# Reordering the token mixer of a two-layer encoder: index scores and selection early, gate columns through DRAM

## The chip, the cores and the metric

One core of one Trainium2 chip runs the whole program in one launch. The metric is the device time of that program in microseconds (us), the median of several runs. Lower is better.

## The reference, cut to what matters

Two layers work on 528 tokens (16 learned meta tokens ahead of 512 frames) of 1024 features. The part that the change touches is the first half of a layer:

```python
xn = rmsnorm(h, mix_norm_g[layer])
proj = xn @ w_in[layer]
(hq, hf, hi, hg, aq, ak, av, iq, ik, iw, gate_a, gate_b) = jnp.split(proj, offsets, axis=-1)
y_a = hgrn2_mixer(hq, hf, hi, hg, lower_bounds[layer], hgrn_norm_g[layer])
y_b = dsa_mixer(aq, ak, av, iq, ik, iw, idx_k_norm_g[layer], cos_a, sin_a, cos_i, sin_i, topk)
merged = (jax.nn.sigmoid(gate_a) * (y_a @ w_branch_hgrn[layer])
          + jax.nn.sigmoid(gate_b) * (y_b @ w_branch_dsa[layer]))
h = h + merged @ w_out[layer]
```

`hgrn2_mixer` is a gated linear recurrence with 4 heads of 128, then a norm per head and a swish output gate. `dsa_mixer` scores every query against the keys with 8 small index heads (`sum_h w * relu(q_idx . k_idx)`), keeps the 132 best keys of each query under a chunk-causal mask, and does softmax attention with 8 heads over 2 key heads on those. The two gates `gate_a` and `gate_b` are 1024 columns each. The second half of a layer, a mixture of 32 experts of which two are used per token, is not touched.

## The kernel before, in words

The 528 tokens lie in five tiles: 16 tokens and four times 128. Everything is float32. A projection is made from three products of rounded parts (high by high, high by low, low by high), so each piece of a weight needs a high part, which ACT writes (`high_part`, L1486), and a low part, which POOL subtracts (`low_part`, L1754), both by quarters of 128 columns. The weights come in chunks of 512 columns through two slots (`CHUNKS`; a chunk's load waits for the last job of the chunk two before it). There is one buffer for the high parts of nearly all chunks, so the high part of a quarter has to wait until TensorE has used the same quarter of the chunk before (`HIGH_AFTER`).

The order of the work is written out by hand. `plan_jobs` lists the TensorE jobs of a layer; job n uses quarter n mod 4 of PSUM, takes it when job n-4 has been read out, and every engine walks the same list with its own share of the work. Jobs of one kind: `k3`, `k2`, `k1` are the index and attention columns of the projection, `hi`, `hf`, `hq`, `hg` the recurrence's, `ga` and `gb` the 16 blocks of 128 gate columns, eight of each, 48 matmuls a block. `it` and `at` are transposes, `ix` the index scores (8 heads for each of the tiles 1 to 4), `lv` the 4x8 levels of the recurrence's products within a tile, `kt`, `su`, `ot` its state and output, `on` the norm, `wa` and `wb` the two branch products, `qk`, `pt`, `pv` the attention, `wo` the output product.

The order of jobs before the change: `k3 k2 k1 hi`, then `it` and `at` of each tile, `hf`, `hq`, the index scores of tile 1, the 32 levels with one index score behind every second (tiles 2 and 3), the index scores of tile 4, the state, `hg`, `on`, `ga` 0 to 7, `wa` 0 to 7, the attention in ten groups (a tile and a key head each), `gb` 0 to 7, `wb`, `wo`.

A level with products goes round four engines: VectorE (DVE) subtracts (`differences`, L1107 and L1108), ACT takes the exponential (`level_exp`, L1549), POOL multiplies (L1792 and L1793), TensorE multiplies (L665 to L676), DVE takes the result out (`take_level`). Two buffers alternate: the differences of product m+2 wait for POOL's product m. An index score is read by ACT (relu, L1544, two buffers) and added up by DVE (L1090). DVE's gate mathematics of one head of `hf` is `gate_in` and `gate_out` (L1057 to L1072), with three activations on ACT between (L1532 to L1534). The selection is 17 rounds of eight maxima and their replacement on DVE (L1217, L1222), and it stands in DVE's list behind the state, with `hgrn_output` (L1192 to L1194) after seven rounds.

ACT applies the sigmoid to each `ga` block right out of PSUM (L1599), DVE multiplies the `wa` block by it (`gated`, L1203). The `gb` blocks follow the attention because their sigmoids overwrite the softmax buffer (L1635). ACT splits the attention's output (`yh`, L1642), POOL makes its low part (L1806), and for each of eight columns of `wb` DVE multiplies by the gate (L1276), adds (L1278) and, once ACT has made the high part (L1648), subtracts it (`merged_low`, L1271). SyncE issues all the weights' DMAs in one list. In the first layer only, POOL also issues four DMAs of 1 MB (L1779) that clear rows in DRAM out of the buffer `AT`; DVE waits for them before the levels, as these write `AT`.

## Time and profile before

| | us |
|---|---|
| median of 3 runs | 2030.24 (2028.77 to 2033.95) |
| the profiled execution, its own time | 2032.07 |
| its span, first to last instruction | 2030.4 |
| TensorE (PE) busy | 1575.7 (78%) |
| DVE, ACT, POOL busy | 754.5, 543.2, 472.7 |
| mean granted TensorE clock | 0.845 of full speed |

The span holds two layers of about equal length. In the first, the projection of the mixer starts at 44.6 us, the output product `wo` at 585.5 and ends at 643.1, and the experts run from about 700 to 990. In the second the projection starts at 1046.6 and `wo` at 1584.1. A window of the trace is given in us from the span's start. [...]

### The profile page before, as it was taken

The numbers are of one execution on the slowest core, as the hardware profiler recorded it, in microseconds if no ns is written. First come the engines' busy times: TensorE is split into PE (matmuls) and PEld (weight loads), VectorE is DVE, ScalarE is ACT, GpSimd is POOL, SyncE is SP. The second block draws the span as 40 slices with busy tenths as digits, with TensorE's granted clock in tenths as the row PEclk, the third lists the DMA queues.
The fourth block names the chain that finished last, engine by engine and source line by source line (L and its number), as shares of the span: only waits on it lengthen the run. The fifth ranks groups of instructions, "written<-read, shape, count | busy, mean of one in ns | idle before, by whom it ended". The sixth has DMA issues, their size and how long they took to land.

```text
span 2030.4 us, 31814 instructions
## 1 busy us (share of the span) xinstructions
PE 1575.7 (78%) x11236; PEld 1193.3 (59%) x11236; DVE 754.5 (37%) x1772; ACT 543.2 (27%) x988; POOL 472.7 (23%) x349
## 2 busy tenths in 40 slices
PE   2998569967998597777459976799689986978771
PEld 2778349944976454444247863698379674545440
DVE  3018777944041311101241287696432223110103
ACT  3235432235221021111222444330543120111111
POOL 5312642100440010010143236230105101110002
PEclk9999559969998599989779975699589976999995
DMA  4224001210144199999832120011105343999995
GB/s 155 83 83 166 2 1 43 84 42 1 66 178 182 64 354 377 385 383 379 287 115 75 51 84 2 1 64 63 42 1 191 115 167 118 370 383 383 385 394 172
DMA packets 90628, 329.47 MB, mean 162 GB/s; under 512 B 10832, under 2 KB 11216, under 8 KB 73600
## 3 DMA queue, kind: packets, MB, share of 16 engines
q1 hardware_dynamic: 67536, 267.89, 35.2%
q0 software_dynamic: 9344, 33.95, 5.2%
q10 hardware_dynamic: 13616, 25.90, 3.6%
q8 instruction: 78, 1.28, 0.3%
q14 instruction: 54, 0.44, 0.1%
HBM read 296.00 MB, written 31.72 MB: 161 GB/s over the span
## 4 chain that ended last, share of the span: by engine, by line
PE 44%; issue 16%; SPq 15%; DMA 10%; DVE 8%; POOL 4%; ACT 3%; ACTq 0%; DVEq 0%; POOLq 0%
PE ps L585 14%; PE ps L608 12%; SPq L482 10%; SPq L487 4%; PE ps L850 4%; DMA gu_ring<-w_expert_up 3%; PE ps L595 3%; DMA r<-w_expert_up 3%; POOL gate_up_low L1754 2%; PE ps L776 2%; PE ps L871 2%; DMA r<-yrow,sidx 1%; PE ps L808 1%; PE ps L769 1%; PE ps L752 1%
## 5 line engine op out<-in xcount | busy, mean ns | idle before, releaser
L1754 POOL TENSOR_TENSOR gate_up_low<-gu_ring,chunk_high_a 128x1024 fp32r<-128x1024 f32 x80 | 193.1, 2434 | 531.6 <-ACT chunk_high_a L1486 531.6
L608 PE MATMUL ps<-x_high,gate_up_low 128*128 128x264 f32 (+1 forms) x928 | 265.5, 286 | 0.0
L608 PE MATMUL ps<-x_high,chunk_high_a 128*128 128x264 f32 x896 | 255.7, 285 | 3.5 <-POOL gate_up_low L1754 3.2
L608 PE MATMUL ps<-x_low,chunk_high_a 128*128 128x264 f32 x896 | 254.4, 284 | 0.0
L1817 POOL DMA_INDIRECT r<-xrow,idx x64 | 57.0, 890 | 663.0 <-PE ps L839 445.8
L608 PEld LDWEIGHTS ps<-x_high,gate_up_low 128*128 128x128 f32 (+1 forms) x928 | 173.4, 187 | 0.7
L850 PE MATMUL ps<-gu_ring,r 128*64 128x256 f32 x1024 | 131.3, 414 | 54.2 <-DMA gu_ring<-w_expert_up 52.9
L608 PEld LDWEIGHTS ps<-x_high,chunk_high_a 128*128 128x128 f32 x896 | 168.3, 188 | 5.4 <-issue 5.4
L608 PEld LDWEIGHTS ps<-x_low,chunk_high_a 128*128 128x128 f32 x896 | 168.5, 188 | 0.0
L585 PE MATMUL ps<-gate_up_low,x_high 128*128 128x512 f32 (+1 forms) x400 | 159.1, 398 | 0.0
L1388 DVE COPY r<-ps 128x512 f32<-128x512 f32 x64 | 44.2, 691 | 298.3 <-PE ps L839 298.3
L850 PEld LDWEIGHTS ps<-gu_ring,r 128*64 128x64 f32 x1024 | 88.2, 149 | 90.0 <-issue 66.8
L585 PE MATMUL ps<-chunk_high_a,x_high 128*128 128x512 f32 (+1 forms) x240 | 96.5, 402 | 8.7 <-DVE merged_low L1271 8.7
L1668 ACT ACTIVATE r<-ps 128x256 f32<-128x256 f32 x64 | 24.5, 383 | 294.3 <-PE ps L850 294.3
L569 PE MATMUL ps<-tables,pr 128*128 128x128 f32 (+1 forms) x160 | 32.0, 371 | 91.6 <-DVE pr L990 90.0
L1394 DVE TENSOR_TENSOR r<-ps,r 128x128 f32<-128x128 f32 x64 | 18.6, 291 | 222.0 <-ACT r L1673 222.0
L1486 ACT ACTIVATE chunk_high_a<-gu_ring 128x1024 fp32r<-128x1024 f32 x80 | 81.5, 1048 | 33.7 <-DMA gu_ring<-w_in 20.5
L850 PE MATMUL ps<-r 128*64 128x256 f32 x512 | 66.8, 419 | 23.6 <-DMA r<-w_expert_up 23.6
L652 PE MATMUL ps<-r 32*128 32x264 f32 (+3 forms) x160 | 68.8, 686 | 20.6 <-ACT ptb L1544 20.1
L569 PEld LDWEIGHTS ps<-tables,pr 128*128 128x128 f32 (+1 forms) x160 | 28.1, 216 | 95.6 <-issue 95.3
L850 PE MATMUL ps<-expert,r 128*64 128x256 f32 x512 | 68.7, 428 | 19.8 <-DMA expert<-w_expert_up 17.8
L585 PEld LDWEIGHTS ps<-gate_up_low,x_high 128*128 128x128 f32 (+1 forms) x400 | 68.1, 170 | 24.8 <-issue 2.0
(295 smaller groups left out, 3094.3 us busy)
## 6 DMA issues: line engine op xcount, KB each, us to landing
gu_ring<-w_in SPq DMA_DIRECT2D x20, 2048.0 KB, 8.3
gu_ring<-w_expert_gate SPq DMA_DIRECT2D x32, 1024.0 KB, 28.4
gu_ring<-w_expert_up SPq DMA_DIRECT2D x32, 1024.0 KB, 27.8
dn_ring<-w_expert_down SPq DMA_DIRECT2D x32, 1024.0 KB, 27.8
expert<-w_expert_gate SPq DMA_DIRECT2D x16, 1024.0 KB, 28.1
expert<-w_expert_up SPq DMA_DIRECT2D x16, 1024.0 KB, 27.2
expert<-w_expert_down SPq DMA_DIRECT2D x16, 1024.0 KB, 28.2
r<-w_expert_gate SPq DMA_DIRECT2D x16, 1024.0 KB, 28.6
```

What stands on the lines that cost most here:

```text
L482: sp.dma_start(wgu[b][:, m, :, :], a[name][bass.ds((L * NE + e) * D, D), :].rearrange("(p c) f -> p c f", p=P)).then_inc(sem[f"wg{b}"], 16)
L487: sp.dma_start(wdn[b], a["w_expert_down"][bass.ds((L * NE + e) * FF, FF), :].rearrange("(j p) n -> p j n", p=P)).then_inc(sem[f"wd{b}"], 16)
L569: last = tr(s[:, c * P:c * P + TS[i]], xn[0:TS[i], i % 2, c:D:KC], ident[0:TS[i], 0:TS[i]])
L585: last = mm(s[0:TS[i], 0:n], x[:, c, T0[i]:T0[i] + TS[i]], w[:, c, :], start=c == 0 and k == 0, stop=c == KC - 1 and k == 2)
L595: last = mm(o[:, lo:hi], lhs(c), rhs(c, lo, hi), start=c == 0, stop=c == nk - 1)
L608: last = mm(o[:, lo:hi], w[:, c, quarter(name, j)], x[:, c, lo:hi], start=c == 0 and k == 0, stop=c == KC - 1 and k == 2)
L652: last = mm(o[0:TS[i], lo:hi], ixT[r:r + 32, hd // 4, T0[i]:T0[i] + TS[i]], ixT[r:r + 32, 2, lo:hi], start=True, stop=True, tile_position= ...
L850: last = mm(slab(1)[m * SLOTS:(m + 1) * SLOTS, u * 512:u * 512 + FF], xT[:, u, c, :], wgu[b][:, m, c, :], start=c == 0, stop=c == KC - 1, ...
L1388: V.tensor_copy(xT[:, u, :, :].rearrange("p c s -> p (c s)"), slab(0)[:, u * 512:(u + 1) * 512]).then_inc(sem["x_ready"], 1)
L1486: A(high[:, :, cols], w[:, :, cols], ACT.Copy).then_inc(sem["part_high"], 1)
L1754: G.tensor_tensor(low[:, :, cols], w[:, :, cols], high[:, :, cols].bitcast(F32), ALU.subtract).then_inc(sem["part_low"], 1)
L1817: pool.indirect_dma_start(xg[0:SLOTS, e % 2, :], None, xrow, bass.IndirectOffsetOnAxis(ap=idx[:, e:e + 1], axis=0)).then_inc(sem[f"xg{e % ...
```

## The change

It does six things, in each layer.

1. The order of jobs becomes: `k3 k2 k1`, `it` of all tiles, then `hi` of tile 0, the index scores of tile 1, `hi` 1, `at` of all tiles, the scores of tile 2, `hi` 2, the scores of tile 3, `hi` 3 and 4, the scores of tile 4 (`index_order`). The index part of the rotary embedding now comes before the attention part on DVE.
2. `hf`, `hq` and then the gate blocks 0 to 3 follow. DVE does the gate mathematics of the four heads and rounds 0 to 8 of the selection in turn. ACT copies `hf` out of PSUM before DVE reads it.
3. The 32 levels follow without index scores. Behind the levels 2, 7, 12, 17, 22 and 27 stands one gate block each (4 to 9), on TensorE, ACT and POOL alike (`level_order`). DVE does a selection round behind every fourth level. The gate blocks 10 and 11 come behind the last level.
4. A gate block is no longer passed through the sigmoid at once: ACT copies it from PSUM to a row of SBUF and issues a DMA of it to a buffer in DRAM (`gate_out`). Behind the attention four DMAs of 1.08 MB bring the gates back, ACT applies four sigmoids over four blocks each, and DVE multiplies `wa` by its gate only then.
5. `hg` is placed between the recurrence's last outputs. In the attention each group gets one more TensorE job in front of its transposes: the gate blocks 12 to 15, then `wa` 0 to 5; `wa` 6 and 7 follow the attention. DVE does `hgrn_output` there and copies `wa` out.
6. The first expert's weights are loaded behind `wb` in place of behind the attention. POOL's low parts up to `ga1` now stand ahead of the four clearing DMAs of the first layer.

```diff
-CHUNKS = ["k3", "k2", "k1", "hi", "hf", "hq", "hg", "ga0", "ga1", "wa", "gb0", "gb1", "wb", "wo0", "wo1"]
-SPLIT = ["k3", "k2", "k1", "hi", "hf", "hq", "hg", "ga0", "ga1", "gb0", "gb1", "wb", "wo0", "wo1"]
+CHUNKS = ["k3", "k2", "k1", "hi", "hf", "hq", "ga0", "ga1", "gb0", "hg", "gb1", "wa", "wb", "wo0", "wo1"]
+SPLIT = ["k3", "k2", "k1", "hi", "hf", "hq", "ga0", "ga1", "gb0", "hg", "gb1", "wb", "wo0", "wo1"]
 UNITS = {u: n for n, u in enumerate((c, q) for c in SPLIT for q in range(1 if c == "k3" else 4))}
 HIGH_AFTER = {**{("hi", q): ("k2", NT - 1) for q in range(4)}, **{("hf", q): ("hi", NT - 1) for q in range(4)},
-              **{("hq", q): ("hf", q) for q in range(4)}, **{("hg", q): ("hq", q) for q in range(4)},
-              **{("ga0", q): ("hg", q) for q in range(4)}, **{("ga1", q): ("ga", q) for q in range(4)},
-              **{("gb0", q): ("ga", 4 + q) for q in range(4)}, **{("gb1", q): ("gb", q) for q in range(4)}, **{("wo0", q): ("gb", 4 + q) for q in range(4)},
+              **{("hq", q): ("hf", q) for q in range(4)}, **{("ga0", q): ("hq", q) for q in range(4)},
+              **{("ga1", q): ("ga", q) for q in range(4)}, **{("gb0", q): ("ga", 4 + q) for q in range(4)},
+              **{("hg", q): ("gb", q) for q in range(4)}, **{("gb1", q): ("hg", q) for q in range(4)},
+              **{("wo0", q): ("gb", 4 + q) for q in range(4)},
               **{("wb", q): ("qk", NT - 1, AH - 1) for q in range(4)},
               **{("wo1", q): ("wb", 7) for q in range(4)}}
+GATES = [("ga", c) for c in range(8)] + [("gb", c) for c in range(8)]
+SLOT3 = 12
...
-def mixed_jobs():
+def index_order():
+    yield ("hi", 0, 0)
+    for i in range(1, NT - 1):
+        for h in range(IH):
+            yield ("ix", i, h)
+        yield ("hi", i, 0)
+        if i == 1:
+            for k in range(NT):
+                yield ("at", k, 0)
+    yield ("hi", NT - 1, 0)
+    for h in range(IH):
+        yield ("ix", NT - 1, h)
+def level_order():
     for m in range(HH * LEVELS):
         yield ("lv", m // LEVELS, m % LEVELS)
-        if m % 2:
-            yield ("ix", 2 + m // 2 // IH, m // 2 % IH)
+        if m % 5 == 2 and m < 30:
+            yield (*GATES[4 + m // 5], 4 + m // 5)
+FILL = GATES[SLOT3:] + [("wa", c) for c in range(8)]
...
-    for c in ("k1", "hi"):
-        last[c] = add(*[(c, i) for i in range(NT)])
-    add(*[(n, i) for i in range(NT) for n in ("it", "at")])
+    last["k1"] = add(*[("k1", i) for i in range(NT)])
+    add(*[("it", i) for i in range(NT)])
+    for kind, m, n in index_order():
+        add((kind, m, n) if kind == "ix" else (kind, m))
     for c in ("hf", "hq"):
         last[c] = add(*[(c, j) for j in range(HH)])
-    add(*[("ix", 1, h) for h in range(IH)])
-    add(*mixed_jobs())
-    add(*[("ix", NT - 1, h) for h in range(IH)])
+    add(*GATES[0:4])
+    for kind, m, n in level_order():
+        add((kind, m, n) if kind == "lv" else (kind, m))
+    add(*GATES[10:12])
     for j in range(NT - 1):
         add(("kt", j), ("su", j))
+        if 0 < j < NT - 2:
+            add(("ot", j - 1))
+    for j in range(HH):
         if j > 0:
-            add(("ot", j - 1))
-    add(("ot", NT - 2), ("ot", NT - 1))
-    last["hg"] = add(*[("hg", j) for j in range(HH)])
+            add(("ot", j + 1))
+        add(("hg", j))
     add(*[("on", h) for h in range(HH)])
-    last["ga0"] = add(*[("ga", c) for c in range(4)])
-    last["ga1"] = add(*[("ga", c) for c in range(4, 8)])
-    last["wa"] = add(*[("wa", c) for c in range(8)])
     groups = [(i, g) for i in range(NT) for g in range(2)]
     add(*[("qk", 0, h) for h in range(4)])
     for n, (i, g) in enumerate(groups):
         if n + 1 < len(groups):
             ni, ng = groups[n + 1]
             add(*[("qk", ni, 4 * ng + r) for r in range(4)])
+        add(FILL[n])
         add(*[("pt", i, g, k) for k in range(i + 1)])
         add(("pv", i, g))
-    last["gb0"] = add(*[("gb", c) for c in range(4)])
-    last["gb1"] = add(*[("gb", c) for c in range(4, 8)])
+    add(*FILL[len(groups):])
...
+            for s_ in range(4):
+                sp.wait_ge(*at(f"gs{s_}", 64))
             settle(sp)
-            load_gate_up(0, 0)
-            load_down(0, 0)
+            for k in range(2):
+                for dst, c0, name in ((sga, 0, "ga_in"), (sgb, 8, "gb_in")):
+                    sp.dma_start(dst[:, 4 * k:4 * k + 4, :], gates[:, c0 + 4 * k:c0 + 4 * k + 4, :]).then_inc(sem[f"{name}{k}"], 16)
+    sp.wait_ge(*at("mg_ready", 8))
+    sp.wait_ge(*at("pe_done", LAST["wb"] + 1))
...
+    for kind, m, n in index_order():
+        if kind == "hi":
+            token_major("hi", 512, xl, ("hi",), (m,))
+        elif kind == "at":
+            attention_rows(m)
+        else:
+            if (m, n) == (1, 0):
+                freed(("it", NT - 1))
+            index_scores(m, n)
+    project("hf", "hf", 0, 4)
+    project("hq", "hq", 0, 4)
+    for n in range(4):
+        gate(n)
...
-    for kind, m, n in mixed_jobs():
-        (level if kind == "lv" else index_scores)(m, n)
-    for hd in range(IH):
-        index_scores(NT - 1, hd)
+    for kind, m, n in level_order():
+        if kind == "lv":
+            level(m, n)
+        else:
+            gate(n)
+    for n in range(10, 12):
+        gate(n)
...
+    cur, rounds = {}, (TOPK + 4) // 8
+    def select(r):
+        for i in range(1, NT):
+            after(prev[i])
+            settle(dve)
+            cur[i] = chained(V.max(top8[0:TS[i], i - 1, :], sc[0:TS[i], i, 0:4 + W[i]]))
+        for i in range(1, NT):
+            after(cur[i])
+            settle(dve)
+            s_ = sc[0:TS[i], i, 0:4 + W[i]]
+            prev[i] = chained(V.match_replace(s_, top8[0:TS[i], i - 1, :], s_, REPL))
+    for j in range(HH):
+        if j == 0:
+            select(0)
+            done(("at", NT - 1))
+        select(2 * j + 1)
+        gate_in(j)
+        select(2 * j + 2)
+        gate_out(j)
...
+    for kind, a_, b_ in level_order():
+        if kind != "lv":
             continue
         m = a_ * 7 + b_ - 1
         if b_ > 0 and m + 2 < HH * 7:
             differences(m + 2)
         take_level(a_, b_)
+        k = a_ * LEVELS + b_
+        if k % 4 == 3 and 9 + k // 4 < rounds:
+            select(9 + k // 4)
+    for r in range(9 + HH * LEVELS // 4, rounds):
+        select(r)
...
+    def branch_rows(n):
+        c = FILL[n][1]
         done(("wa", c))
-        tt(sga[:, c, :], wide(("wa", c)), sga[:, c, :], ALU.mult).then_inc(*free(("wa", c)))
-    prev, rounds = {}, (TOPK + 4) // 8
-    for r in range(rounds):
-        if r == 7:
-            hgrn_output()
-        if r == rounds - 1:
-            for c in range(2):
-                gated(c)
-        cur = {}
-        for i in range(1, NT):
-            if r:
-                after(prev[i])
-                settle(dve)
-            cur[i] = chained(V.max(top8[0:TS[i], i - 1, :], sc[0:TS[i], i, 0:4 + W[i]]))
-        for i in range(1, NT):
-            after(cur[i])
-            settle(dve)
-            s_ = sc[0:TS[i], i, 0:4 + W[i]]
-            prev[i] = chained(V.match_replace(s_, top8[0:TS[i], i - 1, :], s_, REPL))
+        if c == 0:
+            dve.wait_ge(*at("ya_ready", 1))
+        V.tensor_copy(mrg[:, c, :], wide(("wa", c))).then_inc(*free(("wa", c)))
...
+        if m % 4 == 1 and m < 16:
+            hgrn_output(m // 4)
+        if m % 4 == 1 and m >= 21:
+            branch_rows((m - 5) // 4)
+    for n in range(9, len(FILL)):
+        branch_rows(n)
     def merged_low(c):
         dve.wait_ge(*at("mh_ready", c + 1))
-        tt(ml[:, c, :], sga[:, c, :], xh[:, c, :].bitcast(F32), ALU.subtract).then_inc(sem["ml_ready"], 1)
+        tt(ml[:, c, :], mrg[:, c, :], xh[:, c, :].bitcast(F32), ALU.subtract).then_inc(sem["ml_ready"], 1)
+    freed(("wa", 7))
     for c in range(8):
-        freed(("gb", c))
+        dve.wait_ge(*at("sg_ready", 2 * (c // 4) + 2))
+        link(tt(mrg[:, c, :], mrg[:, c, :], sga[:, c, :], ALU.mult))
         done(("wb", c))
         tt(sgb[:, c, :], wide(("wb", c)), sgb[:, c, :], ALU.mult).then_inc(*free(("wb", c)))
         freed(("wb", c))
-        tt(sga[:, c, :], sga[:, c, :], sgb[:, c, :], ALU.add).then_inc(sem["mg_ready"], 1)
+        tt(mrg[:, c, :], mrg[:, c, :], sgb[:, c, :], ALU.add).then_inc(sem["mg_ready"], 1)
...
+    def gate_out(n):
+        name, c = GATES[n]
+        done((name, c))
+        if 3 <= n < SLOT3:
+            act.wait_ge(*at(f"gs{n % 3}", 16 * (n // 3)))
+        settle(act)
+        A(gate_row(n), wide((name, c)), ACT.Copy).then_inc(*free((name, c)))
+        if n < 4:
+            high_part("ga1", n)
+        elif n < 8:
+            high_part("gb0", n - 4)
+        elif n < 12:
+            high_part("hg", n - 8)
+        freed((name, c))
+        act.dma_start(gates[:, n, :], gate_row(n)).then_inc(sem[f"gs{n % 3 if n < SLOT3 else 3}"], 16)
...
+    for j in range(HH):
+        done(("hf", j))
+        A(hb[:, j, :], wide(("hf", j)), ACT.Copy, scale=-1.0).then_inc(*free(("hf", j)))
+        high_part("hq", j)
+        if j == 1:
+            log_gates(0)
+    log_gates(1)
+    for j in range(HH):
+        done(("hq", j))
+        A(hq[:, j, :], wide(("hq", j)), ACT.Copy).then_inc(*free(("hq", j)))
+        high_part("ga0", j)
+        if j == 1:
+            log_gates(2)
+    for n in range(4):
+        gate_out(n)
+        if n == 0:
+            log_gates(3)
...
-    for hd in range(IH):
-        relu(1, hd)
     level_exp(0)
     level_exp(1)
-    for kind, a_, b_ in mixed_jobs():
+    for kind, a_, b_ in level_order():
         m = a_ * 7 + b_ - 1
-        if kind == "ix":
-            relu(a_, b_)
-        elif b_ == 0:
-            high_part("hg", a_)
-        elif m + 2 < HH * 7:
+        if kind != "lv":
+            gate_out(b_)
+        elif b_ > 0 and m + 2 < HH * 7:
             level_exp(m + 2)
...
+    for s_ in range(3):
+        act.wait_ge(*at(f"gs{s_}", 64))
+    settle(act)
+    state_rows(0)
+    state_rows(1)
+    output_rows(0)
+    state_rows(2)
+    output_rows(1)
+    state_rows(3)
...
+    for c in range(4):
+        A(yh[:, c, :], ybT[:, c, :], ACT.Copy).then_inc(sem["yh_ready"], 1)
+    for k in range(2):
+        for x, name in ((sga, "ga_in"), (sgb, "gb_in")):
+            act.wait_ge(*at(f"{name}{k}", 16))
+            settle(act)
+            x = x[:, 4 * k:4 * k + 4, :]
+            A(x, x, ACT.Sigmoid).then_inc(sem["sg_ready"], 1)
...
-    for name in SPLIT[:SPLIT.index("hg")]:
+    for name in SPLIT[:SPLIT.index("gb0")]:
...
+    for kind, a_, b_ in level_order():
+        if kind != "lv":
+            low_part("gb0" if b_ < 8 else "hg", b_ % 4)
+        elif b_ > 0:
+            level_products(a_ * 7 + b_ - 1)
+    for q in range(2, 4):
         low_part("hg", q)
+    for q in range(2):
+        low_part("gb1", q)
```

## Rows read from the trace of the kernel before

**Rows 1.** Busy time by stage of the first layer; x counts instructions.

```profile
core 0: us, PE busy (x) PEld busy (x) DVE busy (x) ACT busy (x) POOL busy (x), PEclk, DMA share, GB/s
...
137.00:146.30 9.30, 6.43 (x47) 6.19 (x46) 0.00 (x0) 8.46 (x14) 7.64 (x4) 0.82 0.67 227
146.30:193.30 47.00, 47.00 (x389) 46.86 (x389) 36.03 (x35) 24.90 (x29) 13.36 (x9) 1.00 0.28 107
193.30:198.20 4.90, 1.28 (x12) 0.84 (x12) 1.71 (x3) 0.96 (x3) 0.00 (x0) 0.88 0.98 328
198.20:272.90 74.70, 45.22 (x941) 27.38 (x941) 56.30 (x139) 30.23 (x54) 47.42 (x57) 0.50 0.07 26
272.90:293.80 20.90, 9.64 (x35) 6.46 (x34) 18.53 (x27) 9.22 (x18) 8.94 (x4) 0.50 0.00 1
293.80:317.60 23.80, 20.98 (x121) 18.84 (x121) 9.10 (x28) 4.38 (x9) 0.00 (x0) 0.67 0.00 1
317.60:344.90 27.30, 27.19 (x211) 26.32 (x209) 23.02 (x78) 10.16 (x13) 13.33 (x8) 1.00 0.08 22
344.90:422.30 77.40, 75.76 (x518) 71.17 (x518) 61.33 (x146) 12.61 (x17) 9.80 (x5) 1.00 0.21 75
422.30:506.00 83.70, 54.28 (x337) 32.19 (x333) 41.51 (x201) 45.25 (x123) 9.38 (x4) 0.76 0.08 26
506.00:553.00 47.00, 46.95 (x384) 46.74 (x384) 0.00 (x0) 14.30 (x20) 20.60 (x10) 1.00 0.13 46
553.00:585.50 32.50, 25.02 (x192) 24.84 (x192) 22.73 (x24) 10.93 (x15) 14.51 (x6) 0.91 0.72 268
```

**Rows 2.** Groups by line from 198.2 to 272.9: busy, mean ns, idle before.

```profile
L1793 POOL TENSOR_TENSOR pr<-r,pr 128x264 f32<-128x264 f32 (+1 forms) x28 | 25.8, 921 | 0.0
...
L1792 POOL TENSOR_TENSOR pr<-r,pr 128x264 f32<-128x264 f32 (+1 forms) x28 | 22.0, 785 | 38.1 <-ACT pr L1549 37.8
L1107 DVE TENSOR_TENSOR pr<-r 128x264 f32<-128x264 f32 (+1 forms) x28 | 19.1, 684 | 5.9 <-DMA yrow<-AT 3.2 <-POOL pr L1793 2.6
...
L1090 DVE SCALAR_TENSOR_TENSOR sc<-ptb,small,sc 128x144 f32<-128x144 f32 (+2 forms) x20 | 13.9, 697 | 12.5 <-ACT ptb L1544 12.2
```

**Rows 3.** Groups by line and shape, 193.3 to 298, DVE: the index scores' sums.

```profile
L1090 DVE SCALAR_TENSOR_TENSOR sc<-ptb,small,sc 128x144 f32<-128x144 f32 x7 | 2.6, 369 | 0.3
...
L1090 DVE SCALAR_TENSOR_TENSOR sc<-ptb,small,sc 128x528 f32<-128x528 f32 x7 | 5.4, 765 | 0.1
```

**Rows 4.** The page's costliest groups: low parts on POOL, high parts on ACT.

```profile
L1754 POOL TENSOR_TENSOR gate_up_low<-gu_ring,chunk_high_a 128x1024 fp32r<-128x1024 f32 x80 | 193.1, 2434 | 531.6 <-ACT chunk_high_a L1486 531.6
...
L1486 ACT ACTIVATE chunk_high_a<-gu_ring 128x1024 fp32r<-128x1024 f32 x80 | 81.5, 1048 | 33.7 <-DMA gu_ring<-w_in 20.5
```

**Rows 5.** Groups by line from 146.3 to 200.2 on ACT: copies out of PSUM.

```profile
L1538 ACT ACTIVATE r<-ps 128x528 f32<-128x528 f32 x4 | 2.3, 600 | 8.9 <-PE ps L608 8.9
```

**Rows 6.** Groups by line from 317.6 to 405 on DVE: the selection, a reciprocal.

```profile
L1222 DVE MATCH_REPLACE8 sc<-small,sc 128x276 f32<-128x276 f32 (+1 forms) x67 | 32.8, 500 | 0.0
L1217 DVE MAX8 small<-sc 128x8 f32<-128x148 f32 (+1 forms) x64 | 28.0, 500 | 0.0
L1192 DVE RECIPROCAL r<-r 128x528 f32<-128x528 f32 x4 | 13.8, 3447 | 4.3 <-ACT r L1594 4.3
```

**Rows 7.** DMA issues, 505 to 600: KB each, us from issue to landing.

```profile
gu_ring<-w_out SPq DMA_DIRECT2D x2, 2048.0 KB, 8.3
...
resid<-hrow SPq DMA_DIRECT2D x4, 512.0 KB, 10.0
```

**Rows 8.** DMA issues, 180 to 207: the clearing of rows in DRAM.

```profile
yrow<-AT POOLq DMA_DIRECT2D x4, 1024.0 KB, 7.3
```

**Rows 9.** Timeline of DVE in the tail, 553 to 590.

```profile
571.70 2.91 DVE L1271 TENSOR_TENSOR merged_low<-r,x_high 128x528 fp32r<-128x528 f32 x1
...
575.89 0.70 DVE L1271 TENSOR_TENSOR merged_low<-r,x_high 128x528 fp32r<-128x528 f32 x1
```

266 lines of the change are left out of this document (129 added, 137 removed).

## The prediction

> **What bounds the kernel now.** I read the busy times by stage first [rows 1]. The mixer of the first layer, from the end of its fourth chunk to the output product (137.0 to 585.5 us), is a chain of stages in which TensorE (PE) either runs without a gap (`hf` and `hq`, 47.0 of 47.0; `gb`, 46.95 of 47.00) or waits for a round of the other engines. The second layer repeats it. PE's idle time is in the levels (74.7 us, 45.2 busy), behind them (20.9, 9.6 busy), in the attention (83.7, 54.3 busy) and in the tail (32.5, 25.0 busy): 78 of the 86 idle us from `hf` on. The change wants to fill these with the gate blocks and `wa`, which run dense elsewhere. A gate block takes 47.0/8 = 5.9 us. I then read the groups of the level stage [rows 2], to see what keeps PE waiting there: POOL's two products (0.79 and 0.92 us, 47.8 us in all) stand in a ring with DVE's differences and ACT's exponential, and POOL waits 38 us for ACT.
>
> **The change part by part**, for one layer, as difference to before.
>
> *Index scores early: +14.* TensorE's work stays. The pace of the scores is DVE's sum, 0.37 us for tile 1 and 0.77 us for tile 4 [rows 3]; with the hand-over I take 0.42, 0.57, 0.72 and 0.86 for the four tiles, 8 x 2.57 = 20.6 us. PE runs four jobs ahead, and `hi` and `at` lie over the rest, so half shows: 10.3. In front of tile 4's relus ACT also makes the four high parts of `hf`, 1.05 each [rows 4]: 4.2. PE's own work on the scores adds some 3, and the 2.9 idle of the old `it`/`at` stretch goes. Bounds +8 and +20.
>
> *Gate mathematics with nine selection rounds: +5, in the first layer +15.* DVE needs 36 us for four heads of gate mathematics (36.03 in the `hf`/`hq` stretch, [rows 1]); ACT's copy of `hf` out of PSUM (0.60, [rows 5]) adds little. A selection round is 28.0/16 + 32.8/16.75 = 3.7 us [rows 6], nine are 33. Waits for ACT between them I put at 8, as ACT's list now has copies and high parts behind each set of activations. So the differences can start 77 us after `hf` does. PE has 12 blocks, 70.8 us, then waits. Before it was 51.9, of which DVE waited 3.2 for the clearing DMAs, at L1107 [rows 2]: 48.7 without. 77 - 23.6 for the four gate blocks that are now in it - 48.7 = +5. In the first layer POOL issues the clearing DMAs only behind the low parts of `ga1`, the last of which needs gate block 3 (70.8), the copies, activations and high parts that ACT's list has there (to 75) and a low part of 2.4: issued by 79. The four DMAs took 7.3 us in the median, and 4 MB at the 400 GB/s of that time is over 10 [rows 8], so they land at 91: 91 - 23.6 - 51.9 = +15. Bounds 0 to +8, and +8 to +20.
>
> *The levels with six gate blocks: +21, the largest term.* Without index scores the ring is shorter: DVE spent 15.6 us on them here and waited 13.7 for their relus [rows 2], and I count half of it, so 74.7 - 15 = 60. But each gate block stops the ring. POOL's list has the low part of the next chunk in front of the next products; that needs its high part, which ACT makes only when PE has finished the block. From the last products to the next ones it is PE's block 5.9 (I take 6.7, as it starts at the low clock), copy 0.6, high part 1.05, low part 2.4, in sum 10.8 with nothing of the ring beside them except DVE's and ACT's share of the next two levels (1.0 saved): 9.8 x 6 = 59. Eight selection rounds are 30 us of DVE: those behind levels 7 and 27 fall beside a gate block, the last one behind the levels, the other five delay the ring by 2.4 of their 3.7 each: 12. Sum 131, against 74.7 + 6 x 5.9 = 110. Bounds: below, POOL's own time, 47.8 + 6 x 10 + 5 = 113 (+3); above, nothing beside anything, 74.7 + 65 + 12 = 152 (+42).
>
> *Behind the levels: -13.* The old 20.9 us held index scores of tile 4. The new ones hold the last selection round 3.7, the masks 1.5, DVE's four heads 12 and the wait of ACT for all gate DMAs before it may write the state's rows, some 3: 20, and the gate blocks 10 and 11 (11.8) lie within. Cover: if DVE were done sooner, they would be seen.
>
> *State, `hg`, norm: -5.* 51.1 before; with `hg` between the outputs and the clock up from the gate blocks (it was 0.67 in the state stage) 46.
>
> *Attention with 12 filling jobs: -22.* Before, `ga`, `wa`, attention and `gb` took 77.4 + 83.7 + 47.0 = 208.1. Twelve blocks have moved out: 137.3. PE's work left is 54.3 - 6 for the higher clock (0.76 now) + 23.6 + 28.6 for `wa` = 100.5. A group has two waits, for the softmax before `pt` and for ACT's copy before `pv`. The fill covers only the first. I leave 15: 115. DVE's load rises by four `hgrn_output` (a reciprocal is 3.45, [rows 6], 4.9 in all each, 20) and eight copies (6) from 41.5 to 67, so it is no bound. Bounds 103 and 125.
>
> *The tail: +19.5.* With T the end of `wa` 7. SyncE's list has the `wo` chunk first (waits for `wa` 7), then the residual's five DMAs, then the gates. The chunk landed 8.3 us after issue and the residual 10.0 after its own [rows 7], so T+11.5; four times 1.08 MB at the same rate (2.7 each) land at T+14 to T+22. ACT's sigmoids of four rows (4 x 0.6) end at T+24, and only then come the high parts of `wo` (T+28.5) and the copies that `merged_low` waits for. DVE has four operations a column in place of three. Alone each takes 0.70, beside POOL's low parts up to 2.91 [rows 9]. Two columns are done before T+24, one and a half go slowly to T+36, the other five at 2.8: T+52, against 32.5 before (from the end of `gb`). Bounds T+40 and T+58.
>
> The first expert's later load costs nothing: it is 3 MB, and the experts start over 100 us behind the tail. Sum of the second layer: 14 + 5 + 21 - 13 - 5 - 22 + 19.5 = +19.5; of the first, +30. Together +49.5 on the profiled execution's 2032.07: 2081.6. That execution lies 1.8 above the median, so I forecast 2080.
>
> [...] The level stage ran at 0.50, with PE 61% busy, and `hg`, dense, at 1.00 [rows 1]. [...]
>
> **The rivals.**
> *Faster, 1992.* The ring restarts quickly (113), the fill covers nearly all of the attention's waits (105), the tail ends at T+42 and the scores cost 8: 8 + 5 + 3 - 13 - 5 - 32 + 9.5 = -24.5, in the first layer -14. For it: 78 us of idle time a layer to be had. Against: POOL's list, and the gates' place behind 4.3 MB of other DMAs. It decides where the levels with their blocks stay under 115 us. Chance 0.18.
> *Much slower, 2141.* [...] 0.08.
> *No change, 2029.* The added waits in levels (+5) and tail (+10) are smaller and cancel the attention's gain: 51 less. The change would only move the idle time. 0.06.
> My forecast has 0.64, with a range of its own of 2050 to 2115; 0.04 is left for what I don't see.
>
> **How the numbers follow.** The range holds my case and reaches towards the faster one, whose half lies within, and up to part of the slower: 2000 to 2122. About 0.3% (6 us) is what a measurement of this kernel can tell from no change. Faster 0.20, within 0.06, slower 0.74.
>
> **What the changed profile would show.** Right: in the levels POOL is idle during each gate block, its next entry is L1754's low part, and from the block's end to the next level's first matmul it is 5 to 7 us; the stage takes about 130 us. In the attention the idle time before `pt` is gone and that before `pv` stays. In the tail DVE waits for the gate DMAs, then for `x_high`, and `wo` starts some 50 us behind `wa` 7. In the first layer DVE waits 10 us for the clearing DMAs. Wrong: level products during a gate block, a level stage under 115 us, or a tail near 35.

## The result and the profile after

The changed kernel takes 2146.27 us (median of four runs, 2140.99 to 2151.6) against 2032.1 (2028.77 to 2035.82) for the kernel before: ratio 1.056, 95% interval 1.052 to 1.060. It is slower by 114 us, where 50 were forecast; the forecast range ended at 2122. The four times of the changed kernel lie in two pairs, 2140.99 twice and 2151.6 twice, so its median is known to some 5 us only; what sets the pairs apart was not looked for. The profiled execution took 2140.99 with a span of 2139.4, against 2032.07 and 2030.4.

The page's first lines:

```profile
span 2139.4 us, 31970 instructions
...
PE 1565.5 (73%) x11236; PEld 1209.1 (57%) x11236; DVE 779.3 (36%) x1788; ACT 562.7 (26%) x1002; POOL 469.1 (22%) x349
```

PE is busy for 1565.5 us, 10 less than before (1575.7), and idle for 574 in place of 455. It has the same 11236 matmuls; all of the loss is its idle time. Where it sits shows in the busy times by stage of the second layer, after and before. The stages are: index part of the projection and scores; `hf` to the first level; the levels; behind the levels; state, `hg` and norm; attention with its fill; tail. The columns are start and end, length, busy time of PE, PEld, DVE, ACT and POOL with their instructions, PEclk (the granted clock of TensorE, 1.00 for full speed), DMA share, GB/s. After:

```profile
1105.80:1224.20 118.40, 115.98 (x539) 83.39 (x539) 28.35 (x61) 39.11 (x76) 24.92 (x11) 0.95 0.21 72
1224.20:1310.40 86.20, 72.58 (x579) 72.38 (x579) 82.23 (x150) 39.76 (x48) 34.97 (x14) 0.92 0.26 87
1310.40:1446.70 136.30, 68.28 (x1193) 63.23 (x1193) 66.76 (x195) 27.19 (x40) 57.07 (x62) 0.66 0.08 29
1446.70:1463.20 16.50, 13.81 (x97) 13.62 (x97) 15.28 (x37) 7.25 (x12) 2.40 (x1) 0.87 0.11 26
1463.20:1520.10 56.90, 47.74 (x328) 45.02 (x328) 7.36 (x16) 14.83 (x23) 15.79 (x9) 0.82 0.16 50
1520.10:1636.30 116.20, 100.15 (x659) 79.49 (x660) 64.78 (x220) 53.65 (x137) 10.77 (x8) 0.93 0.11 42
1636.30:1692.00 55.70, 28.02 (x193) 27.47 (x192) 26.73 (x33) 17.88 (x18) 14.40 (x6) 0.77 0.52 197
```

Before (the attention's row holds all 16 gate blocks and `wa`):

```profile
1046.60:1147.10 100.50, 97.63 (x458) 73.77 (x459) 9.11 (x25) 26.45 (x44) 26.51 (x12) 0.97 0.25 84
1147.10:1195.90 48.80, 48.37 (x399) 47.79 (x397) 37.68 (x36) 26.27 (x33) 11.39 (x5) 1.00 0.14 45
1195.90:1270.70 74.80, 45.28 (x941) 27.46 (x941) 56.34 (x139) 30.23 (x54) 47.47 (x57) 0.51 0.09 30
1270.70:1291.60 20.90, 9.61 (x35) 6.46 (x36) 18.59 (x27) 9.28 (x18) 8.88 (x4) 0.50 0.00 0
1291.60:1342.10 50.50, 47.62 (x328) 44.57 (x328) 32.05 (x105) 14.47 (x22) 13.31 (x8) 0.85 0.04 11
1342.10:1552.20 210.10, 181.89 (x1232) 154.67 (x1232) 102.85 (x346) 72.23 (x159) 39.77 (x19) 0.87 0.14 49
1552.20:1584.10 31.90, 25.15 (x193) 24.97 (x192) 21.95 (x24) 10.93 (x15) 14.50 (x6) 0.93 0.71 261
```

Of the first layer the same cuts give 118.0, 97.1, 137.2, 16.5, 57.2, 116.7 and 55.9 us. A gate block is counted as in the forecast, at 5.9 us in a row, and taken off the stage that it joined (4 blocks, 6 and 2) or left (12). The ledger, in us to before:

| stage | forecast | first layer | second layer |
|---|---|---|---|
| index scores early | +14 | +16.3 | +17.9 |
| `hf` to the first level | +15 / +5 | +21.6 | +13.8 |
| levels | +21 | +27.1 | +26.1 |
| behind the levels | -13 | -16.2 | -16.2 |
| state, `hg`, norm | -5 | +6.1 | +6.4 |
| attention with its fill | -22 | -20.6 | -23.1 |
| tail | +19.5 | +23.4 | +23.8 |
| sum | +30 / +19.5 | +57.7 | +48.7 |

`wo` starts 107.9 us later in the second layer (1692.0 against 1584.1), and `k3` of that layer 59.2 later: the experts between take as long as before, within 0.6 us. The ledger covers this profiled execution (108 us); the 5 us from there to the median are not in it.

**The ring stop.** POOL's timeline around the first gate block of the second layer (start, duration, engine, line, idle time before it):

```profile
1314.27 1.06 POOL L1905 TENSOR_TENSOR pr<-r,pr 128x264 f32<-128x264 f32 x1
1326.20 2.34 POOL L1866 TENSOR_TENSOR gate_up_low<-gu_ring,chunk_high_a 128x1024 fp32r<-128x1024 f32 x1 [10.88 <-ACT chunk_high_a L1553]
1328.50 0.74 POOL L1904 TENSOR_TENSOR pr<-r,pr 128x264 f32<-128x264 f32 x1
```

The exponentials of the next two levels start on ACT at 1315.65 and 1316.61 and take 0.64 us each, so POOL had its inputs. But its list has the low part (L1866) first, which waits for PE's block and ACT's high part. What that does to PE and to DVE, from their timelines:

```profile
1329.99 0.21 PE L702 MATMUL ps<-pr 128*16 128x16 f32 x1 [5.57 <-POOL pr L1905]
```

```profile
1329.97 0.95 DVE L1160 TENSOR_TENSOR pr<-r 128x256 f32<-128x256 f32 x1 [13.11 <-POOL pr L1905]
```

PE stood idle for 5.6 us behind the block. So it does behind five of the six blocks; the second stands ahead of a level without products, which needs nothing from POOL.

**The wait in front of the state**, ACT's timeline:

```profile
1462.64 0.33 ACTq L1626 DMA_DIRECT2D gates<-r  x1
1463.46 0.22 ACT L1679 ACTIVATE small<-r 128x16 f32<-128x16 f32 x1
1470.19 0.59 ACT L1684 ACTIVATE r<-ps 16x512 f32<-16x512 f32 x1 [6.51 <-DMA gates<-r]
```

ACT issues the write of gate 11, makes one more short exponential, and then waits 6.51 us until the write has landed.

**The tail**, ACT's and then DVE's timeline:

```profile
1654.76 1.28 ACT L1755 ACT_TABLE_LOAD   x1 [22.60 <-DMA gate_a<-gates]
...
1662.44 1.97 ACT L1755 ACTIVATE pr<-pr 128x2112 f32<-128x2112 f32 x1 [0.57 <-DMA pr<-gates]
1664.31 3.88 ACT L1553 ACTIVATE chunk_high_a<-gu_ring 128x1024 fp32r<-128x1024 f32 x4
```

```profile
1659.98 0.71 DVE L1341 TENSOR_TENSOR r<-r,gate_a 128x528 f32<-128x528 f32 x1 [23.07 <-ACT pr L1755]
```

The first gate columns are back only 18.5 us behind the end of `wa` (T, 1636.3), the last sigmoid ends at T+28.1, and DVE, idle for 23 us, starts its first column of the merge at T+23.7.

### The profile page after: what moved, and what is told of

Read it like the earlier page. It is cut to its first block and busy times, and to the rows that moved or that the text cites. A ratio compares the mean times of both kernels' runs of the same rounds, so it can differ in the third digit from the quotient of the medians.

```text
span 2139.4 us, 31970 instructions
## 1 busy us (share of the span) xinstructions
PE 1565.5 (73%) x11236; PEld 1209.1 (57%) x11236; DVE 779.3 (36%) x1788; ACT 562.7 (26%) x1002; POOL 469.1 (22%) x349
## 5 line engine op out<-in xcount | busy, mean ns | idle before, releaser
L1866 POOL TENSOR_TENSOR gate_up_low<-gu_ring,chunk_high_a 128x1024 fp32r<-128x1024 f32 x80 | 197.0, 2478 | 527.4 <-ACT chunk_high_a L1553 527.4
L647 PE MATMUL ps<-x_high,chunk_high_a 128*128 128x264 f32 x896 | 275.8, 308 | 11.7 <-DVE small L1306 11.5
L647 PE MATMUL ps<-x_high,gate_up_low 128*128 128x264 f32 (+1 forms) x928 | 280.5, 302 | 0.0
L647 PE MATMUL ps<-x_low,chunk_high_a 128*128 128x264 f32 x896 | 269.9, 301 | 0.0
L647 PEld LDWEIGHTS ps<-x_high,chunk_high_a 128*128 128x128 f32 x896 | 185.9, 207 | 16.1 <-issue 15.0
L647 PEld LDWEIGHTS ps<-x_high,gate_up_low 128*128 128x128 f32 (+1 forms) x928 | 189.4, 204 | 0.6
L647 PEld LDWEIGHTS ps<-x_low,chunk_high_a 128*128 128x128 f32 x896 | 185.9, 208 | 0.0
L909 PE MATMUL ps<-gu_ring,r 128*64 128x256 f32 x1024 | 134.4, 421 | 51.6 <-DMA gu_ring<-w_expert_up 50.3
L1866 POOL TENSOR_TENSOR gate_up_low<-gu_ring,chunk_high_b 128x1024 fp32r<-128x1024 f32 (+1 forms) x26 | 58.5, 2275 | 283.2 <-ACT chunk_high_b L1553 282.9
L1160 DVE TENSOR_TENSOR pr<-r 128x264 f32<-128x264 f32 (+1 forms) x56 | 34.9, 624 | 136.9 <-POOL pr L1905 125.4
L608 PEld LDWEIGHTS ps<-tables,pr 128*128 128x128 f32 (+1 forms) x160 | 28.0, 215 | 97.3 <-issue 97.0
## 6 DMA issues: line engine op xcount, KB each, us to landing
expert<-w_expert_gate SPq DMA_DIRECT2D x16, 1024.0 KB, 28.1
```

The costliest lines, as they stand in the source:

```text
L608: last = tr(s[:, c * P:c * P + TS[i]], xn[0:TS[i], i % 2, c:D:KC], ident[0:TS[i], 0:TS[i]])
L647: last = mm(o[:, lo:hi], w[:, c, quarter(name, j)], x[:, c, lo:hi], start=c == 0 and k == 0, stop=c == KC - 1 and k == 2)
L909: last = mm(slab(1)[m * SLOTS:(m + 1) * SLOTS, u * 512:u * 512 + FF], xT[:, u, c, :], wgu[b][:, m, c, :], start=c == 0, stop=c == KC - 1, ...
L1160: tt(e[:, :, 1, :], b[:, :, 1, :], mid, ALU.subtract)
L1866: G.tensor_tensor(low[:, :, cols], w[:, :, cols], high[:, :, cols].bitcast(F32), ALU.subtract).then_inc(sem["part_low"], 1)
```

## The experiments

All ratios are to the kernel before, timed beside each experiment on the same chip (2031.6 to 2034.3 us there). Gains are counted from the changed kernel's 2146.27. The interval of its ratio, 1.052 to 1.060, is 16 us wide, so a gain of some 10 us is hardly clear of it by the medians alone; there the length of the stage in the trace is the better witness.

### 1. POOL's low parts behind the products

```diff
-                        low_part("gb0" if b_ < 8 else "hg", b_ % 4)
+                        late = [b_, LOW_BEHIND]          # LOW_BEHIND = 4
                     elif b_ > 0:
                         level_products(a_ * 7 + b_ - 1)
+                        if late:
+                            late[1] -= 1
+                            if late[1] == 0:
+                                low_part("gb0" if late[0] < 8 else "hg", late[0] % 4)
+                                late = []
```

> Edit: in the level stage POOL makes the low part of a gate's next chunk quarter behind the fourth products that follow the gate block, not in front of the first. Theory (the ring stops because POOL's list puts the low part, which needs the finished gate block, ahead of products whose inputs are ready): POOL makes the products of the next two levels during the block, PE has no idle time between block and next level (5.6 us now), and the stage loses two levels of the ring (2 x 2.1) and the low part's 2.3 per block, 6 x 12 blocks = some 70 us: 2075. Rival A (the price is the block itself at a mixed clock, 7.6 us, and ACT's list, where the next exponential stands behind copy and high part): the wait only moves one level on, under 15 us gained, 2130 or more. Rival B (POOL is the bound of the ring, so that the low part costs its 2.3 wherever it stands): 4.2 x 12 = 50, 2096.

2083.92 us, ratio 1.026 (1.024 to 1.028): 62 us less, for 70 by the theory. The level stage, and POOL's timeline around the same block, which here runs from 1286.8 to 1295.1:

```profile
1281.20:1386.70 105.50, 66.74 (x1193) 63.15 (x1193) 69.34 (x195) 26.29 (x40) 56.87 (x62) 0.71 0.11 37
```

```profile
1287.26 0.77 POOL L1905 TENSOR_TENSOR pr<-r,pr 128x264 f32<-128x264 f32 x1 [1.13 <-ACT pr L1660]
1287.99 0.75 POOL L1906 TENSOR_TENSOR pr<-r,pr 128x264 f32<-128x264 f32 x1
1288.69 0.73 POOL L1905 TENSOR_TENSOR pr<-r,pr 128x264 f32<-128x264 f32 x1
1289.40 0.92 POOL L1906 TENSOR_TENSOR pr<-r,pr 128x264 f32<-128x264 f32 x1
1297.51 0.74 POOL L1905 TENSOR_TENSOR pr<-r,pr 128x256 f32<-128x256 f32 x1 [7.20 <-ACT pr L1660]
...
1302.58 2.34 POOL L1867 TENSOR_TENSOR gate_up_low<-gu_ring,chunk_high_a 128x1024 fp32r<-128x1024 f32 x1
```

The stage is 30.8 us shorter in the second layer, 5.1 a block. The products of two levels are made during the block, and PE runs these levels right behind it. Both rivals fall (2130 and 2096). What is late next is named in the row: POOL waits for ACT's exponential, which stands behind the copy and the high part.

### 2. The gate columns first in the tail

```diff
                 for n, name in enumerate(CHUNKS):
+                    if name == "wo0":
+                        sp.wait_ge(*at("pe_done", JOBS[("pv", NT - 1, 1)] + 1))
+                        for s_ in range(4):
+                            sp.wait_ge(*at(f"gs{s_}", 64))
+                        settle(sp)
+                        for k in range(2):
+                            for dst, c0, key in ((sga, 0, "ga_in"), (sgb, 8, "gb_in")):
+                                sp.dma_start(dst[:, 4 * k:4 * k + 4, :], gates[:, c0 + 4 * k:c0 + 4 * k + 4, :]).then_inc(sem[f"{key}{k}"], 16)
                     load_chunk(n, name)
...
-                        sp.wait_ge(*at("pe_done", JOBS[("pv", NT - 1, 1)] + 1))
...
```

> Edit: SyncE issues the four gate transfers ahead of the wo0 chunk, the router's weights and the residual, as soon as the last pv is done. Theory (the tail waits for gate columns that stand in the queue behind 4.3 MB): they land some 16 us earlier, the first merged column is made at T+8 in place of T+24, the wo0 chunk still lands before its high parts are wanted, and the tail (wa's end to wo's start, 56 us now) takes about 40: 2 x 16 = 32 us less, 2114. Rival (the bound is DVE's 8 columns of four operations beside POOL's low parts, or the four transfers cannot be faster than what they take now, and wo0 comes later by as much): under 10 us gained, 2136 or more.

2114.16 us, 1.040 (1.038 to 1.042): 32 us less, as the theory said. In the first layer `wa` ends at 591.1 and `wo` starts at 631.8: 40.7 us in place of 55.9. DVE's timeline shows the next wait:

```profile
599.05 0.71 DVE L1346 TENSOR_TENSOR r<-r,pr 128x528 f32<-128x528 f32 x1
608.55 1.96 DVE L1337 TENSOR_TENSOR merged_low<-r,x_high 128x528 fp32r<-128x528 f32 x1 [8.79 <-ACT x_high L1761]
```

ACT's list has the high parts of `wo0` ahead of `x_high`, and their chunk is not there until 604.1.

### 3. The clearing transfers earlier

```diff
                 for name in SPLIT[:SPLIT.index("gb0")]:
+                    if name == "hf":
+                        pool.wait_ge(*at("at_clear", 1))
+                        settle(pool)
+                        with pool.If(L < 1):
+                            for n in range(XBLK * SLOTS // (2 * P)):
...
                     for q in range(1 if name == "k3" else 4):
                         low_part(name, q)
...
-                pool.wait_ge(*at("at_clear", 1))
-                settle(pool)
-                with pool.If(L < 1):
...
```

> Edit: POOL issues the four clearing transfers (first layer only) right before the low parts of hf, not behind those of ga1. Theory (in the first layer DVE waits 11.4 us for them before its first differences): the wait is gone, the first layer's levels start at 249 in place of 260.6, 11 us less, 2135; the second layer is unchanged. Rival (the transfers then share the 16 DMA engines with the chunk loads of hf, hq and ga0, which come late by as much): no gain, 2146.

2133.42 us, 1.051 (1.049 to 1.053): 13 us less, as the theory said (11). The first product's matmul of the first layer comes at 253.5 in place of 263.9. The four transfers took 8.3 us in the median there (8.4 in the changed kernel), and no chunk was missed.

### 4. Waiting only for the ring slots that are overwritten

```diff
-                for s_ in range(3):
-                    act.wait_ge(*at(f"gs{s_}", 64))
-                settle(act)
+                act.wait_ge(*at("gs0", 64))
+                settle(act)
                 state_rows(0)
+                act.wait_ge(*at("gs1", 64))
+                settle(act)
                 state_rows(1)
```

> Edit: ahead of the state's rows ACT waits only for the gate transfers whose ring slots the rows overwrite (slot 0 for the first row, slot 1 for the second), not for all three slots. Theory (the 6.8 us of idle PE before the first state update are ACT's wait for the transfer of gate 11, issued only 0.5 us ahead): the gap goes down to under 1.5 us, 5.5 us a layer, 11 in all: 2135. Rival (DVE's copy of the diagonals, which ends 3 us behind the kt transposes, is the next wait and keeps the update from being followed up): 3 us a layer, 2140.

2135.06 us, 1.050 (1.047 to 1.052): 11 us less. The trace shows it more surely than the medians. The first state update now follows its transposes after 0.68 us:

```profile
1463.64 0.60 PE L752 MATMUL ps<-tables,r 128*16 128x128 f32 x4 [2.67 <-DVE r L1251]
1464.91 2.00 PE L758 MATMUL ps<-r 16*128 16x128 f32 x8 [0.68 <-ACT r L1684]
```

The stage takes 50.3 us (1463.6 to 1513.9) in place of 56.9, the same as before the change (50.5). So the write of gate 11 is all that the stage had lost, and the 5 us that the forecast expected from `hg` among the outputs are not there either.

### 5. The four together

> Edit: the four edits before (low parts behind, gate transfers first, clearing early, ring wait by slot) together. Theory (they shorten four stages that follow each other, so they add): 62 + 32 + 13 + 11 = 118 less than the 2146 of the changed kernel, 2028, no different from the kernel before. Rival (one of them only lets another wait come out, as POOL or the DMA engines are shared): 90 or less, 2056 or more.

2023.17 us, 0.9952 (0.9936 to 0.9968). The four single gains add up to 118.6 (62.4, 32.1, 12.9, 11.2); together they give 123.1. The stages follow each other, and their waits add, as far as medians known to some 5 us can tell. The four edits move no work from one engine to another; they alone take the change from 5.6% slower to half a per cent faster.

### 6, 7 and 9. The level stage taken apart

Experiment 6 puts the six blocks behind the last level:

```diff
 def level_order():
     for m in range(HH * LEVELS):
         yield ("lv", m // LEVELS, m % LEVELS)
-        if m % 5 == 2 and m < 30:
-            yield (*GATES[4 + m // 5], 4 + m // 5)
...
```

> Edit, to the changed kernel alone: the six gate blocks of the level stage are put behind the last level, with blocks 10 and 11 (eight in a row), and their copies, high and low parts with them. Theory (the forecast's base of the level stage, 60 us of ring and 12 of selection, and a price of each block of 5.9 when it stands in a row): levels 72 to 78 us, then 8 x 5.9 = 47 in which DVE's and ACT's work lies: 121 in place of 136.3 + 16.5 = 153, 32 us a layer, 64 in all: 2082. Rival (the ring without blocks is no shorter than before's 75 us, as DVE's selection rounds have taken the place of the index scores in it: 85 or more): 20 a layer or less, 2106 or more.

Experiment 7 leaves out the eight selection rounds in and behind the levels (the masks then keep too few keys):

```diff
-                    if k % 4 == 3 and 9 + k // 4 < rounds:
-                        select(9 + k // 4)
```

> Edit, to the changed kernel alone: the eight selection rounds that stand in and right behind the level stage are left out (so the masks pick too few keys), nothing takes their place. Theory (as in the forecast: the rounds beside a gate block cost nothing, the other five 2.4 of their 3.7): 12 in the levels and 2 behind them, 14 a layer, 28 in all: 2118. Rival A (all hidden beside gate blocks and POOL's products): under 8 in all, 2138 or more. Rival B (every round stands in the ring in full): 8 x 3.7 = 30 a layer, 2087.

Experiment 9 does both:

> Edit: the six gate blocks behind the last level and the eight selection rounds left out (masks pick too few keys), so that the level stage holds the ring alone. Asked: how long the ring is without index scores, blocks and rounds. Theory A (the forecast: 60 us, and 12 for the rounds): the stage is 60 to 64, and as it was 77.8 in the second layer with the rounds, 14 to 18 us shorter per layer: 2060 to 2055. Theory B (a round costs in the ring what it cost beside the blocks, 4.0 us for eight by the run without rounds, and the ring itself is as long as before's 74.7 with index scores, as they lay beside POOL's products): the stage is 72 to 74, 4 to 6 shorter: 2077 to 2081.

The times are 2088.84 us, 1.026 (1.023 to 1.029); 2130.59, 1.048 (1.044 to 1.050); and 2051.47, 1.009 (1.007 to 1.010). Experiment 6 thus gains 57 us, near its theory (64). The level stage of the second layer in each, first 6 (and the eight blocks behind it), then 7, then 9:

```profile
1293.80:1371.60 77.80, 23.16 (x905) 18.95 (x905) 65.54 (x195) 17.85 (x28) 43.64 (x56) 0.50 0.01 2
1371.60:1420.60 49.00, 49.00 (x386) 48.98 (x386) 20.07 (x39) 15.63 (x23) 16.73 (x7) 0.95 0.24 83
```

```profile
1306.80:1439.10 132.30, 70.38 (x1193) 65.34 (x1193) 43.90 (x111) 27.18 (x40) 57.81 (x62) 0.67 0.09 30
```

```profile
1273.40:1333.70 60.30, 23.09 (x904) 18.91 (x904) 46.11 (x111) 17.85 (x28) 47.48 (x56) 0.50 0.01 2
```

The ring alone takes 60.3 us; the forecast's base of 60 was right and theory B of experiment 9 is wrong. The seven rounds that stand in this stage cost 77.8 - 60.3 = 17.5 without the blocks, but only 136.3 - 132.3 = 4.0 with them. DVE then has idle time beside the blocks (13.11 us at the first), which fits; how a round that does not stand beside a block comes to be covered was not followed. The 4.0 are a lower value: the six blocks took 47.9 us in all in experiment 7 and 45.8 in the changed kernel, 2 us that the rounds have nothing to do with. Of experiment 7's three prices (under 4 us a layer, 14, 30) rival A's is the nearest, not my 14, though its time of 2138 or more was not met: the medians put the gain at 16 us, the profiled spans, 2130.0 against 2139.4, at 9. A block costs (132.3 - 60.3) / 6 = 12.0 us without the rounds, 9.8 with them. Behind the levels the same block costs 49.0 / 8 = 6.1. So in the changed kernel the interleave loses 26 us a layer against blocks in a row, whose 126.8 us from the first level to the state compare with 152.8.

### 8. Six together

To the four of experiment 5 come two in ACT's list, one in the levels and one in the tail:

```diff
                     if kind != "lv":
-                        gate_out(b_)
-                    elif b_ > 0 and m + 2 < HH * 7:
+                        held = b_
+                        continue
+                    if b_ > 0 and m + 2 < HH * 7:
                         level_exp(m + 2)
+                    if held is not None:
+                        gate_out(held)
+                        held = None
...
-                for q in range(4):
-                    high_part("wo0", q)
                 for c in range(8):
                     act.wait_ge(*at("mg_ready", c + 1))
                     A(xh[:, c, :], mrg[:, c, :], ACT.Copy).then_inc(sem["mh_ready"], 1)
+                    if 2 <= c < 6:
+                        high_part("wo0", c - 2)
```

> Edit: the four together, and two more in ACT's list: in the levels the exponential of the next level stands ahead of the gate's copy and high part; in the tail the high parts of wo0 stand between the third and the sixth copy of x_high, not ahead of the first. Theory (after the first edit PE waits some 2.8 us behind the two ready levels for that exponential, 1.7 of it for copy and high part, and after the second edit DVE waits 8.8 us in each tail for x_high behind high parts whose chunk is not there yet): 1.7 x 12 = 20 and 2 x 9 = 18 less than the four together: about 1990, faster than the kernel before. Rival (PE's next wait stands right behind: POOL's products in the levels, DVE's 22 us of column work in the tail): under 12 less, 2016 or more, not to be told from before.

2009.62 us, 0.9884 (0.9864 to 0.9905), 13.6 less than the four and faster than the kernel before. It lies between theory (38 less) and rival (under 12 less), nearer to the rival. The tail of the first layer goes from 538.2 to 574.0, 35.8 us, for 40.5 with the four (before: 32.5 [rows 1]), and that of the second gains as much: nearly 10 of the 13.6. The edit in the levels brought little; the level stage of the second layer:

```profile
1244.10:1346.40 102.30, 64.15 (x1193) 60.71 (x1193) 70.11 (x195) 27.20 (x40) 57.41 (x62) 0.73 0.11 38
```

With the four the stage had 105.9 us in this layer, and in the first it has 102.9 in both runs. The rival's next wait is there: in POOL's timeline the third product behind a block waits 5.42 us for PE, which holds the buffer.

```profile
1252.31 0.93 POOL L1911 TENSOR_TENSOR pr<-r,pr 128x264 f32<-128x264 f32 x1
1258.66 0.74 POOL L1910 TENSOR_TENSOR pr<-r,pr 128x256 f32<-128x256 f32 x1 [5.42 <-PE ps L709]
```

In this order a block in the ring costs (102.3 - 77.8) / 6 = 4.1 us, less than the 6.1 in a row: the interleave pays. It did so from experiment 1 on, where a block costs (105.5 - 77.8) / 6 = 4.6.

### 10 and 12. Selection rounds where DVE is idle

Experiment 10 takes four rounds out of the gate mathematics and puts two at each gate block (round 16 comes forward too):

```diff
-                    select(2 * j + 1)
+                    select(j + 1)
                     gate_in(j)
-                    select(2 * j + 2)
                     gate_out(j)
...
+                    if k % 5 == 3 and k < 30:
+                        select(6 + 2 * (k // 5))
                     take_level(a_, b_)
-                    if k % 4 == 3 and 9 + k // 4 < rounds:
-                        select(9 + k // 4)
+                    if k % 5 == 2 and k < 30:
+                        select(5 + 2 * (k // 5))
```

> Edit, to the six together: four selection rounds are moved from the gate mathematics to the levels and one from behind the levels, so that the level stage holds twelve, two at each gate block (one behind the level ahead of the block, one ahead of the taking of the level behind it); five stay in the gate mathematics. Theory (DVE is the bound from hf to the first level and idle beside each block): PE's 13.6 us of idle time ahead of the levels go, as 4 x 3.7 = 14.8 of DVE's work do, the levels stay at 102 us, and 2 us behind them go too: 15 a layer, 30 in all: 1980. Rival (the second round at a block is not covered, as DVE's differences for the next level stand behind it and the ring waits for them): six times 3 us come back in each layer: 2016 or more, no gain over 2010.

1993.53 us, 0.9801 (0.9786 to 0.9815), 16.1 less, for 30 by the theory. The rival falls: the levels hold twelve rounds in place of seven and are 99.4 us long, DVE busy for 90.4 of them. But ahead of the levels PE's idle time went from 13.6 us only to 5.8. The level stage, and one of DVE's groups in the stage ahead of it, which says why:

```profile
1226.30:1325.70 99.40, 60.90 (x1193) 57.48 (x1193) 90.36 (x255) 26.98 (x40) 57.71 (x62) 0.79 0.15 51
```

```profile
L1123 DVE TENSOR_TENSOR pr<-pr 128x528 f32<-128x528 f32 x4 | 2.8, 709 | 15.4 <-ACT pr L1635 15.4
```

In the changed kernel this group (there L1121) waited 2.1 us in all. The rounds had filled the time in which ACT makes exponential and logarithms. Experiment 12 puts the remaining round of each head there:

```diff
-                    select(j + 1)
                     gate_in(j)
+                    select(j + 1)
                     gate_out(j)
```

> Edit, to the kernel with the rounds moved: the one selection round of each head in the gate mathematics stands between DVE's two halves of the head, behind the inputs it hands to ACT, not ahead of them. Theory (the rounds that were moved away had covered ACT's exponential and logarithms: DVE now waits 6.0 and three times 3.1 us for them, 15.3 in all, so that only 7.8 of 14.8 us came off the idle time ahead of the levels): the waits go, DVE is done before PE's twelfth block, and the last 5.8 us of that idle time go in each layer: 12 us, 1982. Rival (ACT's own list, with copies and high parts behind each set of activations, sets the pace and not DVE's order): under 4 us, not to be told from 1993.5.

1985.48 us, 0.9751 (0.9738 to 0.9764), 8 less, for 12 by the theory. The same group now reads:

```profile
L1123 DVE TENSOR_TENSOR pr<-pr 128x528 f32<-128x528 f32 x4 | 2.8, 702 | 7.0 <-ACT pr L1635 7.0
```

The waits go from 15.4 to 7 (6.0 for the first head and 1.0 for the last), and PE's wait for DVE ahead of the first level from 5.8 to 0.7 us. Part of it comes back one step on: before the first product PE now waits 4.8 us for POOL, where it waited 2.5. This is the fastest version, 2.5% under the kernel before and 161 us under the changed one, with the same instructions in another order but for the waits.

### 11. The attention without its fill

The twelve filling jobs of the changed kernel follow the attention in a row, with ACT's and DVE's share of them.

```diff
             add(*[("qk", ni, 4 * ng + r) for r in range(4)])
-        add(FILL[n])
...
-    add(*FILL[len(groups):])
+    add(*FILL)
...
```

> Edit, to the changed kernel alone: the twelve filling jobs (gate blocks 12 to 15 and the eight wa blocks) are taken out of the attention and follow it in a row, with their copies and writes; ACT's high parts of wb stand behind them too. Theory (the fill brings what the forecast gave it, 22 us a layer, and the new waits cost little): the attention with the fill behind it goes from 116.7 to some 137 us, the tail from wa's end stays at 56: 20 a layer, 2186. Rival (the attention gains nothing by the fill, as its waits for the softmax have only become waits behind blocks of 6 to 8 us): 5 a layer or less, 2156 or less.

2210.86 us, 1.086 (1.084 to 1.087), 65 more. The attention, and the jobs behind it:

```profile
472.70:570.00 97.30, 57.62 (x338) 34.83 (x337) 59.82 (x212) 44.39 (x124) 0.46 (x1) 0.68 0.04 16
570.00:622.00 52.00, 52.00 (x323) 47.84 (x322) 4.95 (x7) 8.87 (x13) 14.34 (x8) 1.00 0.17 62
```

149.3 us in place of 116.7: the fill saves 33 us a layer, not the 20 expected. The attention alone takes 97.3 us here, not the 83.7 of before [rows 1]. DVE's list now has `hgrn_output` between the softmax steps, and that is seen when nothing lies beside it: DVE is busy for 59.8 us in place of 41.5, and PE waits 28.7 us for DVE ahead of the transposes where it waited 17.1. The fill hides 52 - (116.7 - 97.3) = 33 of its 52 us.

## Why the prediction was wrong

The direction and most of the mechanisms held; the size did not. The sum was 108 - 49.5 = 58 us short, spread over the terms of the ledger (which themselves add up to 49.0: the first layer's are 29.5, rounded up to 30).

*Index scores early*: +16.3 and +17.9 for +14, within its bounds. In the second layer the scores of the four tiles take PE 2.5, 3.5, 4.2 and 10.0 us, 20 in all. The forecast gave the last tile's share to the four high parts of `hf` between its relus. The trace shows another cause beside it: the last tile's relus wait 4 us in all for DVE, whose sums are slow there. DVE's timeline at one of them, and POOL's:

```profile
1223.65 2.38 DVE L1143 SCALAR_TENSOR_TENSOR sc<-ptb,small,sc 128x528 f32<-128x528 f32 x1 [0.60 <-ACT ptb L1592]
```

```profile
1223.10 5.16 POOL L1866 TENSOR_TENSOR gate_up_low<-gu_ring,chunk_high_a 128x1024 fp32r<-128x1024 f32 x2 [2.23 <-ACT chunk_high_a L1553]
```

Of the eight sums, the four that begin while POOL makes a low part take 2.2 to 2.8 us, the other four 0.77, as in [rows 3], from which the forecast took its pace. So the term came out within its bounds with a part of its cause missing. No run tested it.

*Gate mathematics*: the differences of the second layer start 86.2 us after `hf` where 77 were counted, which were 36 for the mathematics, 33 for nine rounds and 8 for waits. DVE's groups in that stage add up to 39, 36 and 4, and 6.7 for the last index scores: DVE is still at those when `hf` starts, and the forecast had no term for that overlap. The mathematics are longer because single instructions are. The one that grew most:

```profile
L1123 DVE TENSOR_SCALAR pr<-pr 128x528 f32<-128x528 f32 x4 | 8.3, 2070 | 0.0
```

Before the change each of the four took 0.43 us (L1065 there). Here one of the four takes 0.43 still and three take 2.6, and again the three, and only they, begin while POOL makes a low part, in both layers; in experiment 12, where the order puts only one of the four there, one takes 2.6 and three 0.43. That is 6.6 us in this group alone. [rows 9] showed the same in the tail. It does not hit every operation: the reciprocals take 3.45 us beside POOL or not. No run took the low parts away, but the traces leave little room for another cause. In the first layer the clearing transfers landed 97 us after `hf` for the forecast's 91, and experiment 3 takes the wait for them away (the first product 10.4 us earlier, 13 us by the medians).

*Levels*: 136.3 us for 131. The step "each gate block stops the ring" was right in place and cause: POOL waits at its low part (L1866), and experiment 1 takes 5.1 us a block off by moving it. The step's sizes erred in opposite directions. The base of 60 is 60.3 measured. The stop is 12.0 us, not 9.8. In experiment 7, from which the 12.0 come, POOL's pause from one product to the next is 12.8 us in the mean of six blocks where 10.8 were counted: 8.0 for the block and not 6.7, and 0.7 for matmuls of the ring that PE still has ahead of the block, which the forecast had left out. (In the changed kernel a block took 7.6 in the mean of the second layer.) The rounds cost 4.0 us and not 12, because the forecast took 2.4 for each of five, the price in a ring that nothing else stops (2.5 by experiments 6 and 9), though the blocks stop this one and DVE is idle for 13 us beside the first (1316.9 to 1330.0).

*Behind the levels*: 16.5 us for 20, as the wait for the gate writes had been counted here; it fell into the next stage.

*State, `hg`, norm*: the largest single miss, +6 for -5. The failed step is "with `hg` between the outputs and the clock up from the gate blocks 46". There was no such gain: without the wait the stage takes 50.3 us (experiment 4), before it was 50.5, and the granted clock of the stage was 0.82 in the changed kernel and 0.86 in experiment 4, for 0.85 before. And the wait for the write of gate 11 is 6.5 us, not "some 3": that number had no row behind it.

*Attention*: -20.6 and -23.1 for -22. The term was right as a net figure, and its signs came: PE's wait ahead of the transposes is down to 1.5 us, and that ahead of `pv` stays at 5.0 (8.0 before). But experiment 11 shows it to be a fill of 33 us less 14 by which the bare attention is longer, as DVE does more there (the jobs in a row took 2 us less than counted). The forecast gave 22 to the fill and nothing to DVE's added work ("so it is no bound"); that the two errors nearly cancel was luck.

*Tail*: 55.9 and 55.7 us for 52. The cause was right: the gates stand behind 4.3 MB, and experiment 2 gives 15.2 us back in the first layer by order alone. The size was off at the first link: the residual, which stands ahead of the gates, is in at T+15.8 and not T+11.5. The four gate transfers follow some 2.5 us apart, as counted (2.7), but the first lands at T+18.4 and not T+14, so the sigmoids end at T+28.1 for T+24, and the two columns that should have been done by then start at T+23.7. All behind is later by the same 4 us.

So what failed is above all the state's term (11 us in each layer), and with it the sizes of four more to the same side: 6.6 and 8.8 (gate mathematics), 6.1 and 5.1 (levels), 3.9 and 4.3 (tail) and 2.3 and 3.9 us (index scores). The small term behind the levels gave 3 back. The "much slower" rival had nearly the right time, 2141, by luck: its 61 us over the forecast, an estimate, ask for 11.8 us from each of the twelve blocks among levels where 6.7 was counted, and the longest took 8.7. On the clock the forecast's own case came, in kind: each of the twelve blocks began at a PEclk of 0.50 and ended at 1.00. They took 6.6 to 8.4 us in the second layer (6.5 to 8.7 in the first), in a row 6.1. The first block's two parts:

```profile
1316.00:1321.20 5.20, 5.20 (x28) 5.20 (x24) 0.87 (x4) 0.94 (x2) 0.00 (x0) 0.50 0.00 0
1321.30:1324.30 3.00, 3.00 (x26) 2.91 (x24) 0.00 (x0) 0.00 (x0) 0.00 (x0) 1.00 0.00 0
```

A matmul of the first block takes 0.42 us at its start (1316.4) and 0.28 from 1321.2 on, with no gap between, and all six blocks of the second layer start with matmuls 0.22 us apart and end with 0.12.

## What to carry to other kernels

Work that fills the idle time of one engine is worth as much as the lists of the others let it be: with every engine working through an order of its own, look at what each of them has next, and put the inputs of the waiting loop ahead of the side products of the filler. Here four changes of order, none of them of work, were worth 123 us, and one of them, POOL's, decided whether interleaving cost 9.8 us a block or 4.6, against 6.1 in a row. Where a stage is taken out of a wait, ask what it covered: selection rounds were nearly free beside the blocks, and bare waits for ACT came up where they had been.

## What had not been expected

The single gains of four edits in different stages added up within 5 us of 119, which is as close as these medians can tell. The same DVE instruction took 0.43 us, or 2.6 when it began while POOL made a low part: here the place of POOL's work set the price of DVE's. A selection round of 3.7 us of DVE's time cost the level stage 2.5 us without gate blocks and 0.6 with them, so here the price of a round in the ring depended on what else stopped it. And ACT waited 6.5 us for its write of 264 KB from SBUF to DRAM, which landed 7.3 us after its issue, where the four clearing transfers of 1 MB took 8.3 in the median in experiment 3. A chunk of 2 MB was being loaded at the same time; whether that or the transfer itself made it slow was not tried.
